# Index-score pieces paced anew and partly weighed by VectorE; the first layer's attention copies reciprocals instead of the output bank

**Profile.** One profiled execution on the slowest core, in us unless ns is written; L12 is line 12 of the kernel. 1 busy time (PEld: TensorE's weight loads), 2 busy tenths in 40 slices (PEclk: granted clock), 3 DMA queues, 4 the chain that ended last, 5 costly groups with the idle time before them and its releaser, 6 DMA issues. The chain is left out here.

```text
span 2831.5 us, 41755 instructions
## 1 busy us (share of the span) xinstructions
PE 2665.4 (94%) x16695; PEld 2440.5 (86%) x16695; DVE 1299.9 (46%) x2747; ACT 939.8 (33%) x2129; POOL 812.2 (29%) x862
## 2 busy tenths in 40 slices
PE   5989987788899999999999989898999999999999
PEld 5766765566799999999999978678999999999999
DVE  5458999897333222222222366784412222222224
ACT  5355425676523111111111241695321111111110
POOL 5588800000213222222222167312322222222220
PEclk9999989899999999999999999999999999999999
DMA  5212331111202111111111013201111111111111
GB/s 160 58 49 64 110 138 33 40 38 46 93 12 64 45 45 45 45 45 45 45 45 45 30 50 99 73 29 46 30 46 45 45 45 45 45 45 45 45 45 64
DMA packets 90960, 154.75 MB, mean 55 GB/s; under 512 B 12240, under 2 KB 27472, under 8 KB 90640
## 3 DMA queue, kind: packets, MB, share of 16 engines
q1 hardware_dynamic: 72832, 128.74, 14.5%
q10 hardware_dynamic: 17936, 23.35, 2.3%
HBM read 127.13 MB, written 24.92 MB: 54 GB/s over the span
## 5 line engine op out<-in xcount | busy, mean ns | idle before, releaser
L826 PE MATMUL s_banks<-act_hi,ring_hi 128*128 128x352 f32 (+1 forms) x2496 | 818.5, 328 | 5.9 <-DVE act_lo L1915 4.5
L828 PE MATMUL s_banks<-act_hi,ring_lo 128*128 128x352 f32 (+1 forms) x2496 | 814.4, 326 | 0.0
L827 PE MATMUL s_banks<-act_lo,ring_hi 128*128 128x352 f32 (+1 forms) x2496 | 814.1, 326 | 0.0
L1576 POOL TENSOR_TENSOR ring_lo<-raw,ring_hi 128x512 fp32r<-128x512 f32 x264 | 336.2, 1303 | 1151.8 <-ACT ring_hi L1402 1150.5
L826 PEld LDWEIGHTS s_banks<-act_hi,ring_hi 128*128 128x128 f32 x2496 | 468.9, 188 | 8.6 <-DVE act_lo L1915 5.0
L827 PEld LDWEIGHTS s_banks<-act_lo,ring_hi 128*128 128x128 f32 x2496 | 470.3, 188 | 1.0 <-issue 0.3
L828 PEld LDWEIGHTS s_banks<-act_hi,ring_lo 128*128 128x128 f32 x2496 | 468.8, 188 | 0.0
L1966 DVE TENSOR_TENSOR silu_out<-silu_out,s_banks 128x384 f32<-128x384 f32 x132 | 70.2, 532 | 830.1 <-ACT silu_out L1415 830.1
L1977 DVE TENSOR_TENSOR xT<-xT,bank 128x352 f32<-128x352 f32 (+1 forms) x480 | 253.3, 532 | 191.8 <-PE bank L828 191.8
L1415 ACT ACTIVATE silu_out<-s_banks 128x384 f32<-128x384 f32 x132 | 62.7, 475 | 784.2 <-PE s_banks L828 784.2
L826 PE MATMUL bank<-hT_hi,ring_hi 128*128 128x352 f32 (+1 forms) x960 | 313.6, 327 | 0.0
(11 more groups left out here) (165 smaller groups left out, 3741.7 us busy)
## 6 DMA issues: line engine op xcount, KB each, us to landing
raw<-in_w_up SPq DMA_DIRECT2D x176, 256.0 KB, 3.0
raw<-in_w_down SPq DMA_DIRECT2D x88, 256.0 KB, 3.0
raw<-in_w_even SPq DMA_DIRECT2D x40, 256.0 KB, 2.7
raw<-in_w_out SPq DMA_DIRECT2D x32, 256.0 KB, 2.9
scratch_cq<-p_out ACTq DMA_DIRECT2D x18, 256.0 KB, 2.0
q_tok<-scratch_cq SPq DMA_DIRECT2D x9, 512.0 KB, 3.3
xT<-in_xT SPq DMA_DIRECT2D x8, 544.0 KB, 5.2
out_yT<-xT SPq DMA_DIRECT2D x8, 544.0 KB, 2.7
```

The lines of the kernel that those rows point to most:

```text
L826: pe.matmul(out, w_hi, x_hi, start=first, stop=False)
L827: pe.matmul(out, w_hi, x_lo, start=False, stop=False)
L828: return pe.matmul(out, w_lo, x_hi, start=False, stop=last)
L1576: pool.tensor_tensor(ring_lo[:, sl + k, :], raw[:, k % 4, :], ring_hi[:, sl + k, :].bitcast(F32), ALU.subtract).then_inc(lo_done, 1)
```

**Starting point.**

| what | value |
|---|---|
| median of the timed runs | 2831.06 us |
| profiled execution, its own time | 2833.35 us |
| span of the profile | 2831.5 us |
| TensorE, VectorE, ScalarE, GpSimd busy over the span | 94%, 46%, 33%, 29% |
| GpSimd score adds (L1542), 0 to 450 us | 84, 90.3 us, mean 1075 ns |
| ScalarE weightings into relu_w (L1286), 0 to 450 us | 84, 52.9 us, mean 630 ns |
| VectorE passes of two tensors and a scalar, 128x352 (L1569), 0 to 450 us | 24, 16.7 us, mean 695 ns |
| VectorE counts of the top-k (L1722), 0 to 450 us | 137, 103.4 us, mean 792 ns |

**Task.**

```python
rel = relu(einsum('btnd,bsd->btns', iq, ik))          # 8 index heads
score = einsum('btns,btn->bts', rel, iw)
score = where(admissible, score, -inf)
sel_score, sel = lax.top_k(score, topk)
...
p = softmax(logits over the selected keys)            # rows of exponentials, divided by their sums
out = einsum('btkgs,btskd->btkgd', p, vg)
```

**Patch.** Three things are altered. The pieces follow a new table of marks over the units: as many by unit 18 as 32, then 40 by unit 26, 68 by unit 44 and all 96 by unit 51 (before: 3.5 a unit on average from unit 12, all by unit 39). The 16 pieces of tiles 3 and 4 are no longer weighted by ScalarE and added by GpSimd: VectorE multiplies by the weight and adds in one pass, straight from the relu's output; the plan of the top-k is charged for it. In layer 0 the reciprocals are transposed before the probabilities of the step, ScalarE copies them (bank 7) to `y`, and VectorE multiplies `y` by bank 6; layer 1 stays as it was.

```diff
 def pieces_by(u):
-    return min(len(PIECES), max(0, (u - FIRST_PIECE_UNIT + 1) * 7 // 4 * 2))
+    marks = [(FIRST_PIECE_UNIT - 1, 0), (FIRST_PIECE_UNIT + 3, 16), (18, 32), (26, 40), (44, 68), (51, 96)]
+    if u <= marks[0][0]:
+        return 0
+    for (u0, n0), (u1, n1) in zip(marks, marks[1:]):
+        if u <= u1:
+            return n0 + (n1 - n0) * (u - u0) // (u1 - u0) // 2 * 2
+    return len(PIECES)
+
+DVE_PIECES = [i for i, _p in enumerate(PIECES) if _p[0] in (3, 4)]
+
+def pool_pieces(n):
+    return n - sum(1 for i in DVE_PIECES if i < n)
...
-EVEN_PLAN, ODD_PLAN = Plan(EVEN_JOBS, 1, 2), Plan(ODD_JOBS, 2, 3)
+EVEN_PLAN, ODD_PLAN = Plan(EVEN_JOBS, 1, 2, True), Plan(ODD_JOBS, 2, 3, False)
...
         credit = min(credit, 3000) + pe_time * UNIT_SHARE - passes * cols - 500
+        credit -= sum(170 + PIECES[i][3] for i in DVE_PIECES if pieces_by(u - 1) <= i < pieces_by(u))
...
# TensorE, attention
-                        pe.wait_ge(s.o_scaled, plan.count("o", before))
+                        pe.wait_ge(s.o_copy if plan.inv_first else s.o_scaled, plan.count("o", before))
...
-                    pe.wait_ge(s.o_copy, g)
+                    pe.wait_ge(s.o_scaled if plan.inv_first else s.o_copy, g)
...
+                if plan.inv_first:
+                    for use in plan.outs[n]:
+                        transposes(use)
                 for use in plan.early[n]:
                     transposes(use)
                 if 0 <= n - plan.tr_lag < n_steps:
                     transpose_probs(n - plan.tr_lag)
-                for use in plan.late[n]:
-                    transposes(use)
+                if not plan.inv_first:
+                    for use in plan.outs[n]:
+                        transposes(use)
...
# ScalarE, projection
-                        if i >= 2:
-                            act.wait_ge(piece_w, i - 1)
+                        if i - 2 in DVE_PIECES:
+                            act.wait_ge(piece_dve, DVE_PIECES.index(i - 2) + 1)
+                        elif i >= 2:
+                            act.wait_ge(piece_w, pool_pieces(i - 1))
                         act.activation(relu_o[:, i % 2, 0:w], bank(4 + i % 4)[:, 0:w], ACT.Relu).then_inc(piece_relu, 1)
+                        if i in DVE_PIECES:
+                            continue
...
# ScalarE, attention
-                act.wait_ge(s.pv_mm, plan.last_step(g) + 1)
+                if plan.inv_first:
+                    act.wait_ge(s.tr_mm, plan.use_no[("o",) + plan.groups[g]] + 1)
+                else:
+                    act.wait_ge(s.pv_mm, plan.last_step(g) + 1)
                 if g:
                     act.wait_ge(s.o_lo, g)
-                act.activation(b_["y"][:, :], bank(6), ACT.Copy).then_inc(s.o_copy, 1)
+                act.activation(b_["y"][:, :], bank(7 if plan.inv_first else 6), ACT.Copy).then_inc(s.o_copy, 1)
...
# ScalarE, order of a step: copy_out now stands first, ahead of bank7 and probs_out
+                if plan.inv_first:
+                    for use in plan.outs[n]:
+                        copy_out(plan.group_no[use[1:]])
                 for use in plan.early[n]:
                     bank7(use)
...
# VectorE, projection: called for each piece of tiles 3 and 4, behind finish(u - 1) and ahead of the top-k items of unit u
+            def weigh_piece(i):
+                n = DVE_PIECES.index(i)
+                tt, h, c, w, _ = PIECES[i]
+                o, r, weight = SCORE_OFF[tt] + c, relu_o[:, i % 2, 0:w], idx_w[:, tt, h:h + 1]
+                sc = score[:, o:o + w]
+                dve.wait_ge(piece_relu, i + 1)
+                if n:
+                    dve.wait_ge(piece_dve, n)
+                if h:
+                    ins = dve.scalar_tensor_tensor(sc, r, weight, sc, ALU.mult, ALU.add)
+                else:
+                    dve.tensor_scalar(sc[:, 0:w - P], r[:, 0:w - P], weight, None, ALU.mult)
+                    ins = dve.scalar_tensor_tensor(sc[:, w - P:w], r[:, w - P:w], weight, band_mask[:, 512:640],
+                                                   ALU.mult, ALU.add)
+                ins.then_inc(piece_dve, 1)
...
# VectorE, attention
                 dve.wait_ge(s.o_copy, g + 1)
-                dve.wait_ge(s.tr_mm, plan.use_no[("o",) + plan.groups[g]] + 1)
+                if plan.inv_first:
+                    dve.wait_ge(s.pv_mm, plan.last_step(g) + 1)
+                else:
+                    dve.wait_ge(s.tr_mm, plan.use_no[("o",) + plan.groups[g]] + 1)
                 y = b_["y"][:, :]
-                dve.tensor_tensor(y, y, bank(7), ALU.mult).then_inc(s.o_scaled, 1)
+                dve.tensor_tensor(y, y, bank(6 if plan.inv_first else 7), ALU.mult).then_inc(s.o_scaled, 1)
```

More of the change, by code:

```diff
@@ L142, with __init__ @@
 class Plan:
-    def __init__(self, jobs, tr_lag, pv_lag):
-        self.jobs, self.tr_lag, self.pv_lag = jobs, tr_lag, pv_lag
+    def __init__(self, jobs, tr_lag, pv_lag, inv_first):
+        self.jobs, self.tr_lag, self.pv_lag, self.inv_first = jobs, tr_lag, pv_lag, inv_first
         self.tail = pv_lag + 3
@@ L158, in __init__ @@
         self.early = {s: [] for s in range(-1, len(self.steps) + self.tail)}
-        self.late = {s: [] for s in self.early}
+        self.outs = {s: [] for s in self.early}
         self.early[-1] = self.bank_uses(0, "q") + self.bank_uses(0, "k")
@@ L171, in __init__ @@
             for i in range(job.steps // job.og_steps):
-                self.late[f + (i + 1) * job.og_steps - 1 + pv_lag] += [("o", j, i)]
+                self.outs[f + (i + 1) * job.og_steps - 1 + pv_lag] += [("o", j, i)]
         self.groups = [(j, i) for j, job in enumerate(jobs) for i in range(job.steps // job.og_steps)]
@@ L176, in __init__ @@
         for s in self.early:
-            self.uses += self.early[s] + self.late[s]
+            self.uses += self.outs[s] + self.early[s] if inv_first else self.early[s] + self.outs[s]
         self.use_no = {u: n for n, u in enumerate(self.uses)}
@@ L472, in build @@
         piece_add = sem("piece_add")
+        piece_dve = sem("piece_dve")
         idxcache_in = sem("idxcache_in")
@@ L771, in _ @@
             sp.dma_start(v_a[:, 8:12, :], a["cache_a_v"]).then_inc(acache_in, 16)
-            sp.wait_ge(piece_add, len(PIECES))
+            sp.wait_ge(piece_add, pool_pieces(len(PIECES)))
+            sp.wait_ge(piece_dve, len(DVE_PIECES))
             sp.dma_start(kT_a[:, 1024:1536], a["cache_a_kT"]).then_inc(acache_in, 16)
@@ L1277, in act_project @@
                         act.wait_ge(piece_mm, i + 1)
-                        if i >= 2:
-                            act.wait_ge(piece_w, i - 1)
+                        if i - 2 in DVE_PIECES:
+                            act.wait_ge(piece_dve, DVE_PIECES.index(i - 2) + 1)
+                        elif i >= 2:
+                            act.wait_ge(piece_w, pool_pieces(i - 1))
                         act.activation(relu_o[:, i % 2, 0:w], bank(4 + i % 4)[:, 0:w], ACT.Relu).then_inc(piece_relu, 1)
+                        if i in DVE_PIECES:
+                            continue
                         act.wait_ge(piece_relu, i + 1)
-                        if i >= 2:
-                            act.wait_ge(piece_add, i - 1)
+                        n = pool_pieces(i)
+                        if n >= 2:
+                            act.wait_ge(piece_add, n - 1)
                         o = SCORE_OFF[tt] + c
-                        dst = relu_w[:, i % 2, 0:w] if h else score[:, o:o + w]
+                        dst = relu_w[:, n % 2, 0:w] if h else score[:, o:o + w]
                         act.activation(dst, relu_o[:, i % 2, 0:w], ACT.Copy,
@@ L1371, in act_attention @@
             for n in range(n_steps + plan.tail):
+                if plan.inv_first:
+                    for use in plan.outs[n]:
+                        copy_out(plan.group_no[use[1:]])
                 for use in plan.early[n]:
                     bank7(use)
-                if n and plan.late[n - 1]:
-                    out_hi(plan.group_no[plan.late[n - 1][0][1:]])
+                if n and plan.outs[n - 1]:
+                    out_hi(plan.group_no[plan.outs[n - 1][0][1:]])
                 if 0 <= n - plan.tr_lag < n_steps:
                     probs_out(n - plan.tr_lag)
-                for use in plan.late[n]:
-                    copy_out(plan.group_no[use[1:]])
+                if not plan.inv_first:
+                    for use in plan.outs[n]:
+                        copy_out(plan.group_no[use[1:]])
                 if n < n_steps:
@@ L1457, in _ @@
             group_slices(split_hi, act, OUT0, range(4))
-            act.wait_ge(piece_add, len(PIECES))
+            act.wait_ge(piece_add, pool_pieces(len(PIECES)))
+            act.wait_ge(piece_dve, len(DVE_PIECES))
             act_attention(act, 0)
@@ L1535, in pool_project @@
                     for i in range(pieces_by(u - 1), pieces_by(u)):
+                        if i in DVE_PIECES:
+                            continue
```

(27 more changed lines are left out.)

**Effect.** Change in run time: -0.64%.

The changed kernel takes 2814.95 us in the median (2813.49 to 2817.30), against 2831.45 us for the kernel before in the same comparison: a ratio of 0.9936, with a 95% interval of 0.9923 to 0.9949. The profiled execution took 2813.49 us, its span is 2811.7 us and its mean granted clock 0.986 (before 0.982).

What follows compares the result with a forecast made beforehand. The prediction took GpSimd's piece chain, holding up TensorE, to bound mid-projection and VectorE the first layer's attention; 2831 minus about 14 (projection), 2 (top-k counts) and 8 us (reciprocals) gave 2807 us, between 2794 and 2821.

Steps and rivals of the forecast that it cites:

- The projection: Mid-projection, TensorE behind the index pieces: shorter waits and a clock nearer 1.00 gain 12 to 17 us, about 14 summed.
- The terms named: Projection: the 10.2 us relu wait and most of 4 us behind it go; clock nearer 1.00 gives 3 to 6 us.
- The chain that held TensorE: Mid-projection: piece matmuls waited 10.2 us for the relu output, which waits for GpSimd's adds.
- The passes on VectorE: VectorE gains 16 passes of about 0.7 us, 11 us, mostly inside projection time that the plan charges for.
- The top-k items: Top-k may start about three units earlier, so perhaps 4 us of counts leave attention; about 2 us in the sum.
- The strongest adverse way that was named: Late projection: VectorE cannot hold its 11 us of passes, late counts delay attention: about 2838 us; slower by over 0.2%: 0.04.
- The reciprocals: First layer's attention: copying reciprocals before probability transposes saves 6 to 12 us of about 17 us VectorE idle; 8 summed.
- the part not saved: First layer's attention: the rest of about 17 us idle before scaling becomes a wait for the value matmuls.
- The sum: Whole kernel: 2831 minus about 14, 2 and 8 us gives 2807 us, between 2794 and 2821.

**Why the prediction was right, and where its terms were off.**

**The main cause** is the new pace of the index pieces. Before, TensorE waited 13.9 us for the relu output of pieces between 100 and 310 us, and ran at a granted clock of 0.93 from 160 to 260 us (a mean of its two levels, 2.4 and 1.2 GHz); after, it waits 0.8 us, fills the whole stretch and has 1.00. From the first piece to the last matmul of the projection it needs 272.9 us instead of 290.4, 17.5 us less. Two kernels separate the causes, each with one of the two alterations of the pieces; both copy the reciprocals as the changed kernel does, and with the reciprocals alone the stretch took 290.1 us. With the pace changed but all 96 pieces left to GpSimd it took 274.3 us; with the old pace and the pieces of tiles 3 and 4 on VectorE, 283.5 us and 9.8 us of waits. So thinning the pieces over the units carries 15.8 us of it, and the move to VectorE 1.4 us beside it (6.6 us had it been made alone). The number of top-k items in the projection plays no part: with 236 instead of 244 the stretch took 272.9 us as well.

The waits that went are 13.1 of the 17.5 us; the other 4.4 us go with the clock. TensorE's waits in the kernel before from 100 to 310 us (us in total, times, longest), and the piece matmuls behind the longest one there and behind the longest with the old pace and VectorE's passes:

```profile
PE bank L888 <- ACT relu_o L1280: 13.9, 7, 4.8
```

```profile
179.05 1.44 PE L888 MATMUL bank<-ikT,iqT 64*128 64x320 f32 x4 [4.76 <-ACT relu_o L1280]
```

```profile
207.61 1.65 PE L902 MATMUL bank<-ikT,iqT 64*128 64x384 f32 x4 [4.80 <-ACT relu_o L1300]
```

A second long wait of the kernel before, 4.24 us, ends at 213.43 us. In stretches of 10 us its granted clock was 0.88 and 0.78 from 170 to 190 us, 0.66 from 210 to 220 us, and 1.00 in the other twelve from 160 to 310 us: it fell at the two long waits and not at the other five, of 0.3 to 1.5 us. With the old pace and VectorE's passes one long wait was left, the clock was 0.76 and 0.90 from 200 to 220 us, the waits were 4.1 us less and the stretch 6.6 us shorter. So each long wait cost some 2 us beyond itself, an estimate from 17.5 minus 13.1 us for two and 6.6 minus 4.1 us for one.

**The projection** was forecast to gain 12 to 17 us, 14 in the sum, as waits that go and a clock that rises. The mechanism was right and the size a little low. The terms named, 10.2 us and most of 4 us of waits and 3 to 6 us for the clock, come to more than that, some 16 to 20 us; measured were 13.1 us of waits and 4.4 us beside them. So the addition was low, not the terms. The chain that held TensorE was: GpSimd's adds gate ScalarE's weighting, the weighting stands ahead of the next relu on ScalarE, and the relu frees the piece's bank. In the kernel before, ScalarE's waits between 160 and 310 us show it:

```profile
ACT relu_w L1286 <- POOL score L1542: 28.8, 23, 5.0
ACT score L1286 <- POOL score L1542: 16.6, 5, 4.6
```

In the changed kernel neither line is among ScalarE's waits of that stretch. What the prediction did not separate is the two means, a thinner pace and less work for GpSimd; only the kernels with one of them show that the pace nearly suffices. With the pace alone GpSimd was busy 44.89 of 50 us and harmless: its trace has six adds in a row, 8.47 us from 156.74 us on, while TensorE was already at the next units, which bring no or few pieces (its next piece matmul starts at 166.70 us). Under the old pace every unit brought four more, or two.

**The passes on VectorE** were put at about 0.7 us each and mostly inside time that the plan charges for. The 14 full passes take 618 ns in the mean for 384 columns and 896 ns for 512, 10.6 us together. They lie between 135 and 159 us, where VectorE had room (28.29 of 50 us busy from 110 to 160 us), and TensorE waited 0.8 us in all. That step held.

**The top-k items** were the term that failed, though it was small: some 4 us of counts should leave the attention, because the top-k may start earlier, for a gain of about 2 us. It did start earlier (first counting round at 172.1 us against 195.6), the new plan did move 8 items (244 instead of 236) into the projection, and with the output bank copied as before the attention took 350.9 us instead of 356.2. But VectorE, which then carries these counts at the end of the projection, finished the last unit late, so that the first logits stood 10.1 us behind the last matmul, not 3.5. With the items held at 236 the gap was 5.6 us, the attention 349.9 us, and the sum of the stretch moved by 0.7 us (628.4 against 627.7). The shift of counts out of the attention into the end of the projection gained nothing that shows: VectorE is nearly full on either side (37.40 of 40 us from 360 to 400 us, 47.27 of 50 behind it). The strongest adverse way that was named, that VectorE cannot hold its work late in the projection, came about only in part: the passes were long done, the late counts made 4.5 us of the 6.6 us by which the entry into the attention got later, and the attention gave these back. The other 2.1 us are not explained by any run.

**The reciprocals** were put at 6 to 12 us, 8 in the sum, from half of the 33.2 us that VectorE sat idle ahead of the scaling in both layers. The idle time was sized well: layer 0 had 17.5 us, and 11.6 us of it went. The gain was 5.7 us when the reciprocals alone were put in (650.1 to 644.4 us from the first piece to the output projection) and 6.2 us on top of the rest. The other half became a new wait, as mask passes that waited 37.4 us for TensorE then waited 44.0 us with the reciprocals alone. The forecast had the part not saved turn into a wait of the scaling for the value matmuls; no such wait is in the trace. Its reason, that VectorE bounds this stage, holds only while the top-k still gives VectorE work. Up to the last top-k pass (687.7 us before, 682.6 us with the reciprocals alone) 9.5 us of idle time ahead of the scaling went to nothing and the mask passes' waits grew by 3.7 us, from 12.4 to 16.1. Behind it the idle time fell from 8.0 to 5.9 us and the mask passes' waits grew by 2.9 us, from 25.0 to 27.9: nothing was gained there. The 5.9 us are the last group, with no later mask pass to fill the time; it waited 5.4 us before. VectorE's timeline, ahead of and behind such a scaling, behind the last top-k pass, in the kernel before and then with the reciprocals alone (start, length, idle before):

```profile
704.25 0.69 DVE L1860 TENSOR_TENSOR y<-y,bank 128x512 f32<-128x512 f32 x1 [1.26 <-ACT y L1320]
705.27 1.09 DVE L1903 CUSTOM_DVE_ANT_0 L<-s_banks,score 128x896 f32<-128x896 f32 x1 [0.34 <-PE s_banks L1020]
```

```profile
698.21 0.68 DVE L1915 TENSOR_TENSOR y<-y,bank 128x512 f32<-128x512 f32 x1
700.20 1.09 DVE L1958 CUSTOM_DVE_ANT_0 L<-s_banks,score 128x896 f32<-128x896 f32 x1 [1.31 <-PE s_banks L1033]
```

The wait moved from 1.26 us ahead of the scaling to 1.31 us ahead of the next pass (0.34 before).

**The sum.** Forecast were 24 us off 2831, 2807 us with a range of 2794 to 2821; measured 2814.95 us. In the traces the stretch that the change touches got 22.4 us shorter (650.1 to 627.7): 17.5 in the projection, minus 6.6 at the entry, plus 11.5 in the attention, of which 6.2 are the reciprocals. That this is so close to 24 us is partly luck: the projection gave 3.5 us more than its 14, the reciprocals 1.8 us less than their 8, and counts and entry together 3.3 us less than their 2. Ahead of the first piece, where the kernels are alike, the changed kernel's profiled execution lost 2.7 us (104.4 against 101.7) at a granted clock of 0.96 instead of 1.00 from 70 to 110 us; the medians are 16.5 us apart, 5.9 us less than the stretch, and what else makes up this difference is not shown. Which parts of the program take a lower clock in one execution than in the next was not settled.

**What to carry to other kernels.**

When a side chain shares its helper engines with the main work, first ask when it runs, then on which engine: here, spreading the pieces into units where the helper had less else to do brought 15.8 of the 17.5 us, and a second engine for them 1.4 us more. A long wait of TensorE can cost more than itself, by the lower clock at it and behind it (some 2 us for a wait of 4 to 5 us here). An idle time ahead of an instruction is a gain only where its engine has other work to pull forward; where it does not, the same wait returns at the next instruction. Work moved between two stretches that the same engine fills changed where the wait stands, not the time (0.7 us here).

**What the hardware showed that had not been expected.**

One of VectorE's smallest instructions in the top-k, a tensor_scalar on 128x2 values, takes 2.7 times as long in the mean (435 ns against 160), and up to 7 times, while GpSimd works. In the changed kernel, by form, from 200 to 310 us and then from 400 to 640 us, when GpSimd is nearly idle:

```profile
L1772 DVE TENSOR_SCALAR short<-at_least 128x2 int32<-128x2 f32 x20 | 8.7, 435 | 0.0
...
L1772 DVE TENSOR_SCALAR short<-at_least 128x1 int32<-128x1 f32 x20 | 3.1, 154 | 0.7
```

```profile
L1772 DVE TENSOR_SCALAR short<-at_least 128x2 int32<-128x2 f32 x51 | 8.2, 160 | 1.0
```

Its single cases go up to 1.12 us, and one of these lies under a run of GpSimd's adds (the changed kernel's timeline from 360 us; start, length):

```profile
360.85 4.17 POOL L1582 TENSOR_TENSOR score<-score,relu_w 128x512 f32<-128x512 f32 x3 [0.78 <-ACT relu_w L1315]
...
362.50 1.12 DVE L1772 TENSOR_SCALAR short<-at_least 128x2 int32<-128x2 f32 x1
363.65 0.16 DVE L1767 SCALAR_TENSOR_TENSOR candidate<-kth,short 128x2 int32<-128x2 int32 x1
```

The form with one value a partition stays at 154 ns in the same stretch. The Trainium skill's page "SBUF — State Buffer", section "Who interferes with whom", says that a VectorE instruction of this kind can take a pair of ports that it shares with GpSimd, that whoever comes first holds the pair for the whole instruction, and that the form of tensor_scalar which also writes out its accumulator does not take it. The trace agrees: the counts, which are of that form, take 1008 ns for 768 columns from 310 to 400 us, with GpSimd at work (31.71 of the first 50 us), and 1002 ns from 400 to 640 us. That GpSimd's adds cause the long cases is read from this overlap; no run took them away. The late pieces run into this, since they put GpSimd's adds beside VectorE's counting rounds at the end of the projection; what share of the 6.6 us at the entry it makes was not measured by itself.
